# Running the closing stage of an encoder block beside its last FFN pass

## The edit

The p3 blocks of windows 0 and 1 are recorded together with the last pass's FFN windows 2 and 3, those of windows 2 and 3 with FFN windows 4 and 5, and those of windows 4 and 5 by themselves at the end. Within a p3 window the blocks follow each other (`chain`). The four-abreast start offsets are gone. Since the FFN buffers are now live beside p3, the p3 buffers move: rings of 8 become 2, `sg` and `tm` become single, `p` has 4 slots instead of 12, some lie in unused ends of weight banks 1 and 2, and `gfin_bc` lies over `lng_bc` and `lnb_bc`, which are loaded again for the second sequence. The p3 weights are loaded one pass earlier. The rest of the next sequence's weights (`load_p1_weights_b`) is requested after all of p3.

```diff
--- before.py
+++ after.py
@@ -258,6 +258,7 @@
     ones1 = alloc([64], BF16)
     sinkb = alloc([8], F32)
     expsink = alloc([8], F32)
+    LNG_OFF = (top[0] + 63) // 64 * 64
     lng_bc = alloc([512], F32)
     lnb_bc = alloc([512], F32)
     wsT = alloc([8, 128], BF16)
@@ -439,6 +440,8 @@
             ffn_sc = load_ffn_pass(0, 2)
             run(w_groups[0])
         else:
+            S.dma("sp", lng_bc[:, :], lng_d.partition_broadcast(128))
+            S.dma("sp", lnb_bc[:, :], lnb_d.partition_broadcast(128))
             ffn_sc = load_ffn_pass(0, 2)
             run(pending_p1_scales)
             pending_p1_scales = []
@@ -689,68 +692,32 @@
                 yield
 
         banks = [2, 0, 1, 2, 0, 1]
-        interleave(make_cT(0), make_cT(1))
         NP = len(PASSES)
-        for pi in range(NP):
-            if pi + 1 < NP:
-                nxt_sc = load_ffn_pass(pi + 1, banks[pi + 1])
-            else:
-                nxt_sc = load_p3_weights(2)
-            if pi == NP - 1 and seq + 1 < NSEQ:
-                pending_p1_scales += load_p1_weights_a()
-            NW = len(WINDOWS)
-            if pi == 0:
-                for w in range(0, NW, 2):
-                    interleave(make_cT(w + 2), make_cT(w + 3), ffn_window(pi, banks[pi], w), ffn_window(pi, banks[pi], w + 1))
-                    if w == 2:
-                        run(nxt_sc)
-            else:
-                for w in range(0, NW, 2):
-                    interleave(ffn_window(pi, banks[pi], w), ffn_window(pi, banks[pi], w + 1))
-                    if w == 2:
-                        run(nxt_sc)
-                    if pi == NP - 1:
-                        for ww in (w, w + 1):
-                            b0_, nb_ = WINDOWS[ww]
-                            for bq in range(b0_, b0_ + nb_):
-                                rstd_from(h[:, bq, :], D, RMS_EPS, [h[:, bq, :]], dst=rs_ple[:, bq:bq + 1])
-        if debug:
-            for b in range(NB):
-                S.dma("sp", dbg2[seq, b * 128:(b + 1) * 128, :], h[:, b, :])
-
-        top[0] = A_OFF
+        NW = len(WINDOWS)
+
         wg, wp = p3_views(2)
-        gfin_bc = alloc([D], F32)
-        xn3_r = Ring([alloc([D], BF16) for _ in range(2)])
-        dT_r = Ring([alloc([8, 128], BF16) for _ in range(8)])
-        pf_r = Ring([alloc([256], F32) for _ in range(12)])
-        pb_r = Ring([alloc([256], BF16) for _ in range(2)])
-        pT_r = Ring([alloc([2, 128], BF16) for _ in range(8)])
-        sg_r = Ring([alloc([512], F32) for _ in range(2)])
-        tm_r = Ring([alloc([512], F32) for _ in range(2)])
-        S.dma("sp", gfin_bc[:, :], gfin_d.partition_broadcast(128))
-        if seq + 1 < NSEQ:
-            pending_p1_scales += load_p1_weights_b()
-
-        pfs = {}
+        o1 = W_OFF + 1 * WBANK + 18432
+        dT_r = Ring([S.sb_view(o1 + i * 2048, [8, 128], BF16) for i in range(2)])
+        pT_r = Ring([S.sb_view(o1 + 4096 + i * 512, [2, 128], BF16) for i in range(2)])
+        pb_r = Ring([S.sb_view(o1 + 5120 + i * 512, [256], BF16) for i in range(2)])
+        o2 = W_OFF + 2 * WBANK + 20480
+        sg_r = Ring([S.sb_view(o2, [512], F32)])
+        tm_r = Ring([S.sb_view(o2 + 2048, [512], F32)])
+        pf_slots = [alloc([256], F32) for _ in range(4)]
+        gfin_bc = S.sb_view(LNG_OFF, [D], F32)
 
         def load_p(b):
-            if b >= NB:
-                return
-            pf = pf_r.next()
-            S.dma("sp", pf[:, :], p_d[seq, b * 128:(b + 1) * 128, :])
-            pfs[b] = pf
+            if b < NB:
+                S.dma("sp", pf_slots[b % 4][:, :], p_d[seq, b * 128:(b + 1) * 128, :])
 
         def p3_block(b):
-            for _ in range((b // 4) * 2):
-                yield
             hb = h[:, b, :]
             dT = dT_r.next()
-            norm_transpose(hb, xn3_r.next(), dT[:, :, :], rs=rs_ple[:, b:b + 1], evac="dve")
-            pf = pfs[b]
+            norm_transpose(hb, xn2_r.next(), dT[:, :, :], rs=rs_ple[:, b:b + 1], evac="dve")
+            pf = pf_slots[b % 4]
             pbf = pb_r.next()
             I("dve", "tensor_copy", pbf[:, :], pf[:, :], r=[pf], w=[pbf])
-            load_p(b + 12)
+            load_p(b + 4)
             pTp = transposes(pbf, 2)
             pT = pT_r.next()
             I("act", "activation", pT[:, :, :], pTp, AF.Copy, r=[pTp], w=[pT])
@@ -777,9 +744,45 @@
             out_stores.append(S.dma("sp", out_d[seq, b * 128:(b + 1) * 128, :], hb))
             yield
 
-        for b in range(12):
-            load_p(b)
-        interleave(*[p3_block(bb) for bb in range(NB)])
+        def p3_window(w):
+            b0_, nb_ = WINDOWS[w]
+            return chain(*[p3_block(bq) for bq in range(b0_, b0_ + nb_)])
+
+        interleave(make_cT(0), make_cT(1))
+        for pi in range(NP):
+            last = (pi == NP - 1)
+            if pi + 1 < NP:
+                nxt_sc = load_ffn_pass(pi + 1, banks[pi + 1])
+            if pi == NP - 2:
+                p3_sc = load_p3_weights(2)
+            if last:
+                if seq + 1 < NSEQ:
+                    pending_p1_scales += load_p1_weights_a()
+                S.dma("sp", gfin_bc[:, :], gfin_d.partition_broadcast(128))
+                for bq in range(4):
+                    load_p(bq)
+            for w in range(0, NW, 2):
+                gens = [ffn_window(pi, banks[pi], w), ffn_window(pi, banks[pi], w + 1)]
+                if pi == 0:
+                    gens = [make_cT(w + 2), make_cT(w + 3)] + gens
+                if last and w >= 2:
+                    gens += [p3_window(w - 2), p3_window(w - 1)]
+                interleave(*gens)
+                if w == 2:
+                    if pi + 1 < NP:
+                        run(nxt_sc)
+                    if pi == NP - 2:
+                        run(p3_sc)
+                if last:
+                    for ww in (w, w + 1):
+                        b0_, nb_ = WINDOWS[ww]
+                        for bq in range(b0_, b0_ + nb_):
+                            rstd_from(h[:, bq, :], D, RMS_EPS, [h[:, bq, :]], dst=rs_ple[:, bq:bq + 1])
+                            if debug:
+                                S.dma("sp", dbg2[seq, bq * 128:(bq + 1) * 128, :], h[:, bq, :])
+        interleave(p3_window(NW - 2), p3_window(NW - 1))
+        if seq + 1 < NSEQ:
+            pending_p1_scales += load_p1_weights_b()
 
     S.emit_all(out_stores)
     return nc
```

## The program it belongs to

```python
c = rmsnorm(h, g_ffn[i])
gate, val = jnp.split(c @ w_up[i], 2, axis=-1)
gate = dwconv3_centred(gate, conv_w[i], conv_b[i])
h = h + (jax.nn.gelu(gate, approximate=True) * val) @ w_down[i]
pg = jax.nn.sigmoid(rmsnorm(h, g_ple[i]) @ w_ple_gate[i])
h = h + (p[i] @ w_ple_proj[i]) * pg
...
return rmsnorm(h, g_final)
```

## The kernel as it stood

| | |
|---|---|
| time, median of 2 runs | 2367.66 us (2364.58 to 2370.73) |
| the profiled execution, time | 2355.89 us |
| the profiled execution, span of its slowest core (core 7) | 2354.3 us |
| spans of the 8 cores | 2345.6 to 2354.3 us |
| TensorE (PE) busy | 1813.8 us, 77% |
| VectorE (DVE) busy | 1343.4 us, 57% |
| ScalarE (ACT) busy | 881.4 us, 37% |
| table loads of ScalarE | 61, 78.3 us |
| chain that ended last | PE 51%, DVE 23%, ACT 12%, issue 8%, DMA 4% |

### One profiled run, no edit

One profiled execution on the slowest core, in us unless ns is written; L12 is line 12 of the kernel. 1 busy time (PEld: TensorE's weight loads), 2 busy tenths in 40 slices (PEclk: granted clock), 3 DMA queues, 4 the chain that ended last, 5 costly groups with the idle time before them and its releaser, 6 DMA issues.

```text
span 2354.3 us, 32908 instructions; the slowest of 8 cores (2345.6 to 2354.3 us)
## 1 busy us (share of the span) xinstructions
PE 1813.8 (77%) x11024; PEld 1021.6 (43%) x11024; DVE 1343.4 (57%) x2518; ACT 881.4 (37%) x1918; POOL 44.7 (2%) x60
## 2 busy tenths in 40 slices
PE   0777677778989898967746777776789999988676
PEld 0444444344555454533324444443345454544332
DVE  1445454545676776665653544445456676676566
ACT  1344454442222222353434454544322222224435
POOL 1000000000000000000000000000000000000000
PEclk9777777778999999987776777778889999999878
DMA  9600000330311202332180000006003202200102
GB/s 185 133 1 1 1 1 1 54 54 1 54 15 27 41 1 45 51 64 70 71 204 29 1 1 1 1 1 90 18 4 51 41 1 41 45 1 1 45 38 106
DMA packets 53191, 93.90 MB, mean 40 GB/s; under 512 B 3105, under 2 KB 31905, under 8 KB 53026
## 3 DMA queue, kind: packets, MB, share of 16 engines
q0 software_dynamic: 38016, 52.20, 15.0%
q1 hardware_dynamic: 15010, 39.60, 5.0%
HBM read 127.21 MB, written 16.78 MB: 61 GB/s over the span
## 4 chain that ended last, share of the span: by engine, by line
PE 51%; DVE 23%; ACT 12%; issue 8%; DMA 4%; DVEq 1%; ACTq 0%; SPq 0%
PE ps L241 51%; DVE big L241 23%; ACT big L241 11%; DMA big<-x 2%; ACT L241 1%; DMA big<-bsrow 1%; DMA big<-p 1%; DVEq L166 1%; ACTq L166 0%; SPq L141 0%; SPq L166 0%
## 5 line engine op out<-in xcount | busy, mean ns | idle before, releaser
L241 PE MATMUL ps<-big 128*128 128x128 bf16 (+8 forms) x11024 | 1813.8, 325 | 527.7 <-DVE big L241 501.8
L241 PEld LDWEIGHTS ps<-big 128*128 128x128 bf16 (+1 forms) x11024 | 1021.6, 105 | 1319.5 <-issue 717.6
L241 ACT ACTIVATE big<-big 128x1 f32<-128x1 f32 (+5 forms) x929 | 389.3, 431 | 668.5 <-DVE big L241 598.1
L241 DVE SCALAR_TENSOR_TENSOR big<-ps,big 128x384 f32<-128x384 f32 (+2 forms) x656 | 397.4, 607 | 241.9 <-ACT big L241 131.2
L241 DVE TENSOR_TENSOR big<-ps,big 128x512 f32<-128x512 f32 (+2 forms) x608 | 354.2, 604 | 226.1 <-PE ps L241 191.5
L241 ACT ACTIVATE big<-ps 128x512 bf16<-128x512 f32 (+5 forms) x472 | 255.4, 608 | 356.2 <-PE ps L241 330.5
L241 ACT ACTIVATE big<-ps,big 128x384 f32<-128x384 f32 (+1 forms) x264 | 164.3, 622 | 305.0 <-PE ps L241 304.5
L241 DVE TENSOR_TENSOR big<-big,ps 128x384 bf16<-128x384 bf16 (+1 forms) x264 | 134.6, 510 | 189.1 <-ACT big L241 185.7
L241 DVE TENSOR_SCALAR big<-big 128x512 bf16<-128x512 bf16 (+5 forms) x344 | 144.1, 478 | 72.0 <-ACT big L241 68.7
L241 DVE TENSOR_TENSOR big<-big 128x512 bf16<-128x512 bf16 (+2 forms) x249 | 123.7, 497 | 33.1 <-ACT big L241 15.8
L241 DVE COPY big<-ps 128x512 bf16<-128x512 bf16 (+1 forms) x128 | 70.2, 556 | 110.6 <-PE ps L241 110.6
(11 more groups left out here) (9 smaller groups left out, 9.1 us busy)
## 6 DMA issues: line engine op xcount, KB each, us to landing
big<-x SPq DMA_DIRECT2D x32, 512.0 KB, 17.9
big<-w_up POOLq DMA_DIRECT2D x16, 1024.0 KB, 15.7
out<-big SPq DMA_DIRECT2D x32, 512.0 KB, 2.7
big<-w_down POOLq DMA_DIRECT2D x8, 1024.0 KB, 22.3
big<-w_in_r POOLq DMA_DIRECT2D x8, 960.0 KB, 17.5
big<-w_up POOLq DMA_DIRECT2D x8, 768.0 KB, 10.6
big<-w_out POOLq DMA_DIRECT2D x4, 1024.0 KB, 33.6
big<-w_pg POOLq DMA_DIRECT2D x4, 1024.0 KB, 12.8
```

Source lines behind the costliest of these rows:

```text
L241: return S.op(eng, lambda e: getattr(e, fname)(*args, **kw), reads=r, writes=w)
```

## Forecast, written ahead of the run

The prediction saw no single engine as the limit in the closing stage, with work handed between engines. Per sequence -10, +8 and +10 make +8, twice +16, plus +6 at the turn: +22 us, hence 2390 us, range 2340 to 2435.

## Measured

New time over old: 1.0487, so slower.

| | before | changed |
|---|---|---|
| time, median | 2381.18 us (10 runs, lowest 2352.94) | 2474.4 us (11 runs, lowest 2472.93) |
| ratio to before | 1 | 1.0487, 95% interval 1.0462 to 1.0512 |
| span of the profiled execution | 2354.3 us | 2470.5 us |
| VectorE busy | 1343.4 us, 57% | 1345.2 us, 54% |
| ScalarE table loads | 61, 78.3 us | 85, 109.1 us |

The median of before holds some disturbed runs; the ratio leaves them out. The spans differ by 116.2 us. Both sequences lose alike: the first normalisation of the second sequence moved from 1213.38 to 1270.54 us, 57.2 us later, and the second sequence adds the other 59.

A forecast was written before the change was run, and what follows sets the result against it.

The forecast's parts named there:

- No operation is removed, and FFN steps have little idle TensorE time to offer.: Closing stage beside the FFN: no operation is removed; TensorE is already busy 69.06 of 80 us in the FFN stretch.
- An FFN window has six steps against twelve, so six blocks share, six run two abreast alone, four close in chains of three and one.: Recorded order per sequence: FFN windows have six steps, three-block windows twelve, so only about six of 16 closing blocks share.
- Six blocks that share with the FFN at 7.2 us a block instead of 8.9, -10 us.: Closing blocks beside FFN steps: 7.2 us each instead of 8.9, despite table loads from alternating Gelu and Sigmoid; -10 us a sequence.
- Six more blocks, two abreast, at 10.2, +8 us.: Next six closing blocks, nothing beside them: 10.2 us each, as two blocks hide less of the final step; +8 a sequence.
- The last four blocks in 46 us instead of 36, +10.: End of each sequence's closing stage, chains of three and one: 46 us instead of 36, +10 a sequence.
- +6 us at the turn of the sequence, because half of the next sequence's w_out is loaded later and its scaling waits for it.: Turn of the sequence: scaling, 8.29 us of VectorE, waits for late w_out; x shares the DMA with it and two broadcasts; +6.
- The range, 2340 to 2435, and slower by over 2% at 0.32.: Whole kernel: 2390 us predicted; chances 0.15 faster by over 2%, 0.53 within 2%, 0.32 slower by over 2%.

## Looking back

### Why the prediction was wrong

**Main cause.** The kernel before ran its closing blocks in groups of four and began each group halfway through the one before, so that up to eight blocks were in flight. The changed one has groups of two, two and then one, each begun only when the former has ended. At the end of every group TensorE waits while ScalarE and VectorE do the last Sigmoid, the square, a table load, Ln, Exp, the final scaling and the next normalisation. Before, that tail was paid once for four blocks, and the next group's matmuls covered it: the wait at a next group's first transposes was 2.77 us, against 7.17 between two pairs. Two runs show it. With two blocks abreast and nothing else of the change (no sharing, old buffers, old loads) the kernel took 2469.38 us, 1.0497 of before, nearly the whole loss (the change: 2474.4 us, 1.0487; 112.6 of the 116.2 us by the profiled spans). With four abreast but each group begun only after the last one ended, it took 2399.01 us, 1.0202. The period from group to group was 23.87 us for two blocks and 40.78 for four, which gives 7.0 us a group plus 8.5 us a block. As an estimate from these: the changed order has nine groups a sequence, of which eight are followed by another, 8 x 7.0 = 56 us a sequence, and each sequence lost 57 to 59. In the trace it stands as TensorE's idle time before its 128x128 matmuls, 36.3 us before and 104.1 after, in the part from the last pass's second FFN pair to the end of sequence 2.

Point by point:

- *No operation is removed, and FFN steps have little idle TensorE time to offer.* Right for the first of the two FFN pairs that were shared, where TensorE was busy 25.98 of 31.5 us; in the second it was busy 11.78 of 24.6. The 111.7 of 169.3 us that the forecast read for the closing stage include that second pair: in the closing stage alone it was 98.24 of 143.0, with eight table loads and not ten.
- *An FFN window has six steps against twelve, so six blocks share, six run two abreast alone, four close in chains of three and one.* Right as a reading of the order.
- *Six blocks that share with the FFN at 7.2 us a block instead of 8.9, -10 us.* Failed. The twelve blocks recorded beside the FFN cost 11.7 us each beyond the FFN pairs' own time, hardly less than the 11.9 (23.87 / 2) of two abreast with nothing beside them. In sum sharing gave back 3 us a sequence, and where it went is told below.
- *Six more blocks, two abreast, at 10.2, +8 us.* The mechanism (two blocks hide less of the final step) was right, the size was not: 11.9. For all twelve blocks the forecast had 104 us against a measured 140.4, so 36 us a sequence, the larger part of the error. The trace of before had the number that was missing. Its groups of four were 33.3 us apart, 8.3 a block, because the next group started two steps in; I divided the whole 143 us by 16 and took 8.9 as what four blocks cost by themselves, without asking what the order between the groups was worth. That start, which the change drops, has no term in the sum.
- *The last four blocks in 46 us instead of 36, +10.* They took 58.5. Single blocks took 16.47 us each.
- *+6 us at the turn of the sequence, because half of the next sequence's w_out is loaded later and its scaling waits for it.* Failed: the wait for x was 17.50 us where it had been 18.93. The half of w_out that now loaded late held nothing up, as the scaling of weights ran to its end while x was still on its way. When the tail was shortened (last four blocks four abreast), the wait did rise, to 25.48 us.
- *The range, 2340 to 2435, and slower by over 2% at 0.32.* The direction was right, the size a fifth: +22 us forecast, some 115 measured.

**Where the gain of sharing went.** The changed kernel's trace shows both halves. The first shared FFN pair and the first two pairs of closing blocks took 70.9 us together (2215.57 to 2286.46), where one after the other they would take 31.5 + 2 x 23.87 = 79.2; the second took 65.1 (2318.78 to 2383.91) against 72.3. So the shared steps did save, some 15.5 us a sequence. But the third pair of closing blocks, which runs beyond the FFN's six steps, is followed on ScalarE by the square, Ln and Exp that the normalisation of the next six blocks needs, 1.63 us a block, and by the next FFN step, all recorded before the next normalisation. Before, that work ran beside FFN matmuls (from 2144.89 to 2155.25 us), with TensorE busy for 22.10 us on end. Now TensorE waited 18.30 us at the first seam and 12.42 at the second, where four blocks have it, instead of 7.17 (timelines, before and then changed):

```profile
2142.52 22.10 PE L241 MATMUL ps<-big 128*128 128x512 bf16 x125 [0.62 <-DVE big L241]
```

```profile
2325.75 1.01 PE L241 MATMUL ps<-big 128*128 128x128 bf16 x8 [18.30 <-DVE big L241]
...
2412.87 1.01 PE L241 MATMUL ps<-big 128*128 128x128 bf16 x8 [12.42 <-DVE big L241]
```

From the third pair's start to the next FFN step (2286.46 to 2318.78) passed 32.3 us, 8.4 more than a pair takes, and the sixth pair (2383.91 to 2411.97) took 28.1, 4.2 more. That is 12.6 of the 15.5 us. The split is rough, as the 31.5 us hold one such seam already; the 3 us that are left are firm. No run moved this work away from the seams, so this account is read from the trace alone.

Smaller parts of the loss, each with its number: table loads went from 61 to 85, 31 us of ScalarE. The Trainium skill ("ScalarE: Activation LUTs", What ACT_TABLE_LOAD costs) has 1283 ns for the load and a further 1380 ns of drain for each switch. The trace agrees on the load, 1283 ns. It doesn't show the drain: a load starts 0.08 us after the instruction before it, and the next activation 1.30 us after the load started. The section Table sets: the hidden batching unit of the same page of the Trainium skill says to batch activations by set. The run with two single blocks offset by half a block goes the same way, with 109 loads and 1.0693, though its lower clock took a part too. A single Sigmoid buffer and a single product buffer, put alone into the kernel before, cost 1.0052; two abreast, a block by itself took 16.47 us with them and 16.51 without.

TensorE's clock took a part as well. In the closing stage of sequence 1 it was granted 0.78 before, 0.72 with two abreast, and the same matmuls were busy 111.05 us instead of 98.17. In both orders it went to its lower level (0.50, 1.2 GHz) once in each group of sequence 2 and back to 1.00 (2.4 GHz) while the group's matmuls ran. Windows of such a stretch, before and then two abreast (columns: TensorE matmul, its weight load, VectorE, ScalarE, GpSimd busy, then the granted clock):

```profile
2247.40:2261.10 13.70, 9.56 (x44) 4.77 (x45) 5.58 (x10) 5.94 (x14) 0.00 (x0) 0.50 0.01 1
```

```profile
2285.14:2298.78 13.64, 7.92 (x33) 3.84 (x35) 4.87 (x8) 3.11 (x7) 0.00 (x0) 0.50 0.22 87
```

In this group of before it fell between the transposes, with little for TensorE to do; two abreast it fell within the wait. Nine groups go through that where four did. So I take the 12.9 of the 57.8 additional us as something that comes with the number of groups, and not as a second cause; no run held the clock and changed the order.

The advice that this change follows is in the Trainium skill as well ("Perfetto Trace Analysis", Optimization Strategy): performance "may be improved by interleaving those regimes". The shared stretches here agree, by 7 to 8 us each, but no kernel as a whole gained by it: the seams took most of that back, and the SBUF that the FFN buffers kept occupied was what had held the groups of four.

What stays open: what sharing would bring with the groups of four and their early start both kept, that ScalarE work out of the way and the loads undisturbed; and what groups of two would cost if each began halfway through the former. Neither was tried. Of the 59 us that sequence 2 lost, 3.2 fall before the last pass's second FFN pair, and their cause wasn't looked for.

### What to carry to other kernels

Before you merge two stages, ask what the later one's own order hides: how many items are abreast, and how the next group starts under the present one. Read the period from group to group, and find out from the trace what one group costs by itself; a stage that goes down from four abreast to two pays its fixed chain twice as often, and work of a neighbour helps only in the rounds in which it is really recorded. Look at the seams too: small work that used to run under the neighbour's matmuls can end up alone there. Keep the width and the early start first, and spend only the SBUF that is left. And count what an offset does to the switches of activation tables: with one block on each side they came per block (109 loads), with four on each side per group (61).

### What was not expected of the hardware

A table load cost 1.28 us and no more in every run (61, 85 and 109 loads, mean 1283 ns each). The same 480 matmuls of the closing stage were busy 98.17 us at a granted clock of 0.78 and 111.05 us at 0.72 (472 of them recorded), so about a fifth of what a sparser order cost stands in the trace as slower matmuls.
